# Moving a paired transpose load, splitting a weight load, issuing rows earlier and re-ordering one product in a two-phase hybrid encoder kernel

### What is the reference?

```
h = rms_norm(x) @ w_in -> u | v | g | z | xBC | dt          # x: 34 tiles of 128 tokens x 1024
a_out = u * (W_s @ layer_norm(v) + b) * silu(g)             # mixed inside chunks of 128 tokens, 8 heads
xBC = silu(causal_conv(xBC)); y = ssd_scan(x, dt, A, B, C)  # 16 heads of 64, state 128
b_out = rms_norm((y + x * d_skip) * silu(z))
out = rms_norm(x + [a_out | b_out] @ w_out)
```

### Which lines change?

Four edits. In the first phase, `mix(0)` of blocks 1 to 8 comes behind the x product of head 1. In block 0, `h_row` of tiles 8 to 11 is issued at heads 1 to 4 (before: 2 to 5), and `x_in` of tiles 12, 13, 14, 15 at heads 4, 5, 5, 6 (before: 5, 6, 7, 7). `sp_half(1)` leaves the end of the first phase and comes in the second phase behind `sp_aT(0)`, `sp_xr(0)` and `sp_rfl(2)`. `Wo` is loaded in two steps, the second behind `x_decayed(1)`. The z blocks of block 1 are spread over tiles 0 to 3 as 2, 2, 1, 1 (before 2, 2, 2, 0).

```diff
@@ pe_project
+                def mix(h):
                     pe.wait_ge(*xh_done(m))
...
                     mix_full.inc(ins)
+
+                for h in range(8):
+                    block(Wx, CO[XS[h][0]], ld_wx[CO[XS[h][0]] // 2], x_full)
+                    if m > 0 and h == 1:
+                        mix(0)
+                    if h == 1:
+                        pe_actot(m, wait_ring())
+                    if h == 3:
+                        pe_agT(m, wait_ring())
+                    block(Wg, h, ld_wg[h // 2], g_full)
+                    block(Wu, h, ld_wu[h // 2], u_full)
+
+                    if m == 0 or h > 0:
+                        mix(h)
@@ sp_project
-                    if 2 <= h < 6 and m + 2 < NB and h - 2 < ntil(m + 2):
+                    if 1 <= m and 2 <= h < 6 and m + 2 < NB and h - 2 < ntil(m + 2):
                         h_row(4 * (m + 2) + h - 2)
-                        if 1 <= m and m + 3 < NB and h - 2 < ntil(m + 3):
+                        if m + 3 < NB and h - 2 < ntil(m + 3):
                             x_in(4 * (m + 3) + h - 2)
-                    if m == 0 and h >= 5:
-                        for i in ([h - 5] if h < 7 else [2, 3]):
+                    if m == 0:
+                        if 1 <= h < 5:
+                            h_row(7 + h)
+                        for i in ([], [], [], [], [0], [1, 2], [3], [])[h]:
                             x_in(12 + i)
...
             st_a(8, 7)
-            sp_half(1)
@@
+        def z_of(t):
+            if t < 4:
+                return [(1, zb) for zb in ((2, 3), (4, 5), (6,), (7,))[t]]
+            return [(t // 4 + 1, 2 * (t % 4) + b) for b in range(2) if t < 32]
@@ pe_scan (and act_scan, with silu_z)
-                if t < 32 and t != 3:
-                    m, zb = (1, 2 * t + 2) if t < 3 else (t // 4 + 1, 2 * (t % 4))
-                    z_block(m, zb, P, read_P, 0)
-                    z_block(m, zb + 1, P, read_P, 1)
+                for m, zb in z_of(t):
+                    z_block(m, zb, P, read_P, zb % 2)
@@ pool_scan
-            for c in range(4):
+            def wo_part(c):
                 ld_wo[c // 2].inc(nc.gpsimd.dma_start(out=Wo[:, 4 * c:4 * c + 4, :], in_=wod[4 * c:4 * c + 4].rearrange("k p n -> p k n")))
+
+            wo_part(0)
+            wo_part(1)
             x_decayed(0)
             for t in range(36):
...
                 if t + 1 < 34:
                     x_decayed(t + 1)
+                if t == 0:
+                    wo_part(2)
+                    wo_part(3)
@@ sp_scan
                 if t == 0:
+                    sp_half(1)
                     ld_nf.inc(nc.sync.dma_start(out=nf_bc[:], in_=nfw.partition_broadcast(128)))
```

More of the change, by code:

```diff
@@ L1726, in act_scan @@
                     final(t - 2)
-                if t < 32 and t != 3:
-                    m, zb = (1, 2 * t + 2) if t < 3 else (t // 4 + 1, 2 * (t % 4))
+                for m, zb in z_of(t):
                     silu_z(m, zb, R0)
-                    silu_z(m, zb + 1, R0)
                 if 1 <= t < 35:
```

### What did one profiled run look like?

One profiled execution on the slowest core, in us unless ns is written; L12 is line 12 of the kernel. 1 busy time (PEld: TensorE's weight loads), 2 busy tenths in 40 slices (PEclk: granted clock), 3 DMA queues, 4 the chain that ended last, 5 costly groups with the idle time before them and its releaser, 6 DMA issues.

```text
span 1141.1 us, 22748 instructions; the slowest of 8 cores (1126.8 to 1141.1 us)
## 1 busy us (share of the span) xinstructions
PE 1077.9 (94%) x6744; PEld 556.0 (49%) x6744; DVE 938.6 (82%) x1382; ACT 678.2 (59%) x1200; POOL 372.2 (33%) x321
## 2 busy tenths in 40 slices
PE   5998899999999999999999679999999999999986
PEld 4443444444444444444456334555555555555553
DVE  3588888988888898968898648888888888889886
ACT  5675748475574846546565445666666666666642
POOL 4513424233242333424435322222222222222350
PEclk9999999999999999999999879999999999999999
DMA  7999873545454453534782875656566777666754
GB/s 222 247 159 185 218 209 106 175 135 139 159 141 159 124 168 111 150 97 106 181 190 95 211 214 133 205 145 199 161 183 153 201 182 200 161 168 176 176 186 130
DMA packets 215894, 190.03 MB, mean 167 GB/s; under 512 B 87745, under 2 KB 190189, under 8 KB 213566
## 3 DMA queue, kind: packets, MB, share of 16 engines
q1 hardware_dynamic: 198766, 171.80, 54.2%
q0 software_dynamic: 17008, 16.78, 9.5%
HBM read 114.78 MB, written 70.41 MB: 162 GB/s over the span
## 4 chain that ended last, share of the span: by engine, by line
PE 80%; DVE 6%; ACT 4%; issue 4%; DMA 3%; SPq 1%; DVEq 0%; ACTq 0%; POOL 0%; POOLq 0%
PE R L687 28%; PE MO L1602 10%; PE MO L1593 10%; PE R L1494 8%; PE R L648 5%; PE R L649 5%; DVE acc L1035 3%; PE R L1515 2%; DMA XF<-rd 1%; PE R L1526 1%; PE R L1549 1%; PE R L1536 1%; PE R L1552 1%; PE R L1583 1%; PE MO L721 1%
## 5 line engine op out<-in xcount | busy, mean ns | idle before, releaser
L1035 DVE SCALAR_TENSOR_TENSOR acc<-raw,cst,acc 128x512 f32<-128x512 bf16 (+1 forms) x324 | 300.0, 928 | 47.3 <-ACT raw L843 19.1
L1156 POOL TENSOR_TENSOR aTr<-mx,ug 128x512 bf16<-128x512 f32 (+1 forms) x72 | 90.0, 1249 | 336.6 <-DVE mx L1064 302.2
L687 PE MATMUL R<-xT,Wx 128*128 128x512 bf16 (+1 forms) x864 | 192.5, 368 | 4.8 <-ACT raw L843 3.1
L1865 POOL TENSOR_TENSOR hTf<-hTf,cdp 128x1024 f32<-128x1024 f32 x31 | 59.0, 1903 | 320.1 <-ACT hTb L1683 320.1
L835 ACT ACTIVATE acc<-R,cst 128x512 f32<-128x512 f32 (+1 forms) x108 | 81.2, 752 | 110.8 <-PE R L687 109.6
L687 PE MATMUL R<-xT,Wg 128*128 128x512 bf16 (+1 forms) x576 | 130.7, 370 | 4.9 <-DVE VagA L944 4.1
L1593 PE MATMUL MO<-Wo,aT 128*128 128x512 bf16 x544 | 131.5, 386 | 0.7 <-DVE XR L1781 0.7
L687 PE MATMUL R<-xT,Wu 128*128 128x512 bf16 (+1 forms) x576 | 129.2, 367 | 0.0
L1602 PE MATMUL MO<-Wo,bT 128*128 128x512 bf16 x544 | 126.8, 379 | 0.0
L687 PEld LDWEIGHTS R<-xT,Wx 128*128 128x128 bf16 x864 | 79.6, 98 | 81.4 <-issue 5.9
L1676 ACT ACTIVATE Mt<-R 128x512 bf16<-128x512 f32 x136 | 77.0, 596 | 61.1 <-PE R L1515 60.8
(11 more groups left out here) (249 smaller groups left out, 1913.7 us busy)
## 6 DMA issues: line engine op xcount, KB each, us to landing
XF<-xp SPq DMA_DIRECT2D x32, 512.0 KB, 5.1
XR<-xp SPq DMA_DIRECT2D x32, 512.0 KB, 4.6
yp<-XR SPq DMA_DIRECT2D x32, 512.0 KB, 5.3
actd<-actb SPq DMA_DIRECT2D x96, 128.0 KB, 2.5
aT<-atd SPq DMA_DIRECT2D x17, 512.0 KB, 5.9
atd<-aTr SPq DMA_DIRECT2D x64, 128.0 KB, 3.5
xtd<-xT SPq DMA_DIRECT2D x8, 1024.0 KB, 7.6
xT<-xtd SPq DMA_DIRECT2D x8, 1024.0 KB, 6.6
```

The costliest lines, as they stand in the source:

```text
L687: ins = nc.tensor.matmul(P[:, 0:T], lhsT=W[:, kk, c * 128:(c + 1) * 128], rhs=X[:, kk, 0:T], start=(kk == 0), stop=(kk == 7))
L1035: ins = nc.vector.scalar_tensor_tensor(out=A, in0=src, scalar=cwb[:, p, k:k + 1], in1=A, op0=ALU.mult, op1=ALU.add)
L1156: aT_ready.inc(nc.gpsimd.tensor_tensor(out=aTr[h % 4][:, 0:T], in0=mx[:, h % 2, 0:T], in1=ug[h % 2][:, 0:T], op=ALU.mult))
L1865: hdec_ready.inc(nc.gpsimd.tensor_tensor(out=H, in0=H, in1=cd, op=ALU.mult))
```

### How long did it take before?

| | |
|---|---|
| median of 3 runs | 1143.58 us (1143.54 to 1167.55) |
| profiled execution | 1142.43 us, span of its slowest core 1141.1 us |
| spans of cores 0 to 7 | 1130.6, 1141.0, 1126.8, 1136.3, 1130.6, 1141.1, 1128.3, 1137.3 us |
| mean granted TensorE clock, cores 0 to 7 | 0.989, 0.985, 0.990, 0.988, 0.990, 0.983, 0.992, 0.985 |

### What happened to the run time?

Slower: a run takes 0.9% more time than it did.

| | before | after |
|---|---|---|
| median | 1144.21 us | 1157.13 us |
| ratio after / before | | 1.009, 95% interval [1.0057, 1.0123] |
| profiled execution | 1142.43 us | 1147.42 us |
| spans of cores 0 to 7 | | 1138.8, 1145.0, 1137.1, 1144.7, 1146.4, 1135.2, 1144.0, 1142.5 us |

The medians hold all runs; the ratio leaves out those in which the cores of one die ran at a lower clock, and the others lie between 1147.4 and 1159.5 us for the change, so its profiled execution is the fastest of them. The change made the kernel slower: 0.9% of 1144 us is 10 us, of which the two profiled executions, 1142.43 and 1147.42 us, show half.

What follows compares the result with a forecast made beforehand. TensorE, 94% busy, was taken to bound the kernel; gains of 5.5 + 4.5 + 2.5 + 6.5 = 19 us on core 5, taken as 17 because the slowest core counts, gave 1126.5 us, 8 in 10 between 1119 and 1136.

Steps and rivals of the forecast that it cites:

- Block 0: an h row stored one head sooner: Block 0: TensorE's 4.11 us wait for decay rows and 1.4 us of slow clock go; all 5.5 us back.
- Block 0: the loads of x for block 3 one head sooner: Block 0: hides ScalarE's wait for x, 3 us of TensorE idle, plus an estimated 1.5 us of clock.
- Blocks 1 to 8: the mixing product behind an x product: Blocks 1 to 8: an x product put ahead covers TensorE's 4.5 us of mixing-bank waits; 2.5 us counted.
- Passage between the phases: Between phases: TensorE's 8.23 us wait for tile 2's rows goes, 2.5 left for the pair; 5.5 won, 1 of clock.
- Half of `Wo` later: Passage: with the rows ahead, it ends TensorE's 8.23 us wait for tile 2's rows; no size of its own.
- The strongest case against: Passage and block 0: late pair costs 8 us, then a Wo wait; VectorE swallows gains; about 1142 us, no chance given.

### Why was the prediction wrong?

The forecast was 1126.5 us, 17 us won. Measured: ratio 1.009, about 10 us lost. The main cause is the move of the pair load (`sp_half(1)`) into the second phase: the transposing load of the second pair of tiles started about 8 us later behind the end of the first phase, and while the bytes of `Wo` were already moving. Its issue took 9.3 to 23.0 us instead of 4.9 to 9.1, and TensorE waited 4.8 to 20.2 us for it (11.3 in the mean), where it had waited 7.1 for the rows of tile 2. With the pair load alone put back the ratio fell from 1.009 to 1.0029; with all of `Wo` issued later instead, behind the transpose, it fell to 0.9972.

The second cause is in block 0, where the early loads of x and stores of h delayed the last weights. With the pair load put back the ratio was still 1.0029, 95% interval 1.0013 to 1.0044. With these loads and stores put back instead, TensorE's waits for weights fell from 9.2 us to 0.8 in the mean and the first phase ended at 627.0 us instead of 631.3; the ratio of that kernel, 1.0066, is by itself not clear of 1.009.

The parts, from ratios to the kernel before on the same chip: the mixing product alone 0.9985; with the pair load and the block 0 edits each put back in turn 1.0029 and 1.0066. So the block 0 edits cost about 0.0044 of 1143 us, 5 us, and the pair load with the split of `Wo` about 0.0081, 9 us; with 1.7 won that makes 12.6 lost, against 10 measured. The intervals reach 0.0016 to 0.0044 to either side, so the 5 and the 9 may each be off by 2 to 5 us. Both also hold the spread of the z blocks, and the 5 the split of `Wo`.

Point by point:

- *Block 0: an h row stored one head sooner frees VectorE's row buffer, and TensorE's wait for the decay rows goes with its slow clock, 5.5 us in all.* Failed twice. The wait was sized on core 5, which had the most of it (4.1 us; 3.0 in the mean), and only 0.9 of it went: 2.1 stayed, nearly the same on every core. And what came behind was not looked at: the last slices of the weights, issued by GpSimd at 42 to 47 us, landed late already before the change, and two cores waited 2.5 and 3.7 us for them. A TensorE that comes sooner meets them sooner.
- *Block 0: the loads of x for block 3 one head sooner end ScalarE's wait, 3 us and 1.5 of clock.* TensorE's wait for ScalarE's result did go (1.5 us in the mean, 3.1 on core 5, to none). The price was left out of the sum: loads of 0.5 MB each moved ahead in a stretch whose DMA engines were full (9 tenths busy from 29 to 114 us on core 5 before). The last slice of `Wu` landed 75.2 us after its issue instead of 65.2, and TensorE waited 9.2 us in the mean for weights, plus slow clock behind it. With the x loads alone put back it landed after 68.7 us, the waits were 2.9, and the first phase ended 5.6 us sooner, at 625.7.
- *Blocks 1 to 8: the mixing product behind an x product, 2.5 us of the 4.5 us of waits for its PSUM bank.* This came as forecast: the 4.5 went and 2.1 came back at the PSUM ring, and alone the edit gave about 1.7 us, with an interval that just reaches none.
- *Passage between the phases: 6.5 us won, with 2.5 us of wait left for the pair.* This is the step that failed most. That the pair would land later and that the product of its B and C rows needs it just there was seen; the size was 2.5 us for a measured 11.3. Two things were missed. The rows of tile 2 are issued only after a semaphore of tile 0's decay products, so the pair load behind them inherited that wait: its transpose began 4.0 to 4.8 us after the tail product (the end of the first phase) before and 11.7 to 13.3 after. And its duration was taken as fixed, though it depends on what moves beside it. On core 4 the pair had landed at 638.2 us (628.37 plus 9.8) with 10.1 us in hand before the product that needs it (648.24); in the change it landed at 671.1, 12.6 us late.
- *Half of `Wo` later helps to free the rows of tile 2.* The runs speak against it: with the pair load put back and `Wo` still split, the wait for the rows was 7.0 us in the mean, as before (7.1). It is the order on SyncE's queue that removed that wait: with the pair load ahead of the rows again, in the second phase, it was back with 7.1.
- *The strongest case against had the pair's transpose so late that TensorE waits 8 us for it, then a wait for the second half of `Wo`, and block 0's gains swallowed by VectorE, with the time staying at about 1142 us.* The first part came, with 11.3 us. TensorE waited for `Wo` on no core of the change, and what took block 0's gains were late weights and not VectorE. The time came out about 12 us above that case.

The spread of the z blocks over tiles 0 to 3 went into no sum. In the kernel before, all eight cores stand for 1.98 us in tile 3, which had no z block, and with the spread none does; core 4, before:

```profile
690.98 0.39 PE L1526 MATMUL R<-VS,Mt 128*128 128x64 bf16 x8 [1.98 <-DVE bT L1757]
```

The stretch from the first `out_b` to the end took 0.9 to 1.2 us less in all kernels that had the spread, 461.8 to 462.1 in the mean for 463.0, and 463.1 with the mixing product alone; the spread was not run alone. Nor was a kernel with the mixing product, the spread and `Wo` late, but block 0 as before, to which these parts point.

The Trainium skill (DMA: Bandwidth & Descriptors, section Queues, rings and completion order) says that each DMA engine takes turns, packet by packet, between the queues that have work for it, and its section SWDGE vs HWDGE vs iDMA that transfers started by different engines end up on the same 16 DMA engines and interleave. Both stalls here agree with it: GpSimd's weights landed 10 us later when SyncE's loads of x and stores of h moved ahead (6.5 of it gone with the x loads put back), and SyncE's transpose took up to 23.0 us with `Wo` issued by GpSimd some 6 us ahead of it, but at most 9.2 with `Wo` issued 4.0 us behind. How far the transpose's own way of working adds to that no run here separates.

### What carries over to other kernels?

Before moving a transfer ahead, list what else is in flight and who needs it next: in a stretch where the DMA engines are full, 1.5 to 2 MB moved forward are time taken from something else, here from the last weights. Before moving one back behind another on the same queue, add three numbers: the waits that the other one has in front of it, the slack that the moved one has at its user on the slowest core, and its duration beside the traffic it will now meet. A wait removed is worth at most what lies between it and the next resource that is just in time, and where the slowest core is timed, size each term on all cores, not on the one the page shows.

### What was not expected of the hardware?

The issue of one 640 KB transposing load held SyncE's queue for 4.7 to 23.5 us depending on when it was issued beside the 4 MB of `Wo` on another queue: 4.8 to 9.2 us with `Wo` issued 4.0 us behind it, 4.9 to 9.1 with `Wo` 1.4 to 2.6 behind, 5.3 to 13.4 with the first 2 MB 0.2 to 0.3 behind, and 9.3 to 23.0 with the first 2 MB 5.3 to 7.8 ahead. Within one execution of the change it varies from core to core by as much as between kernels. The spread of the passage over the cores moved with it (40.4 to 48.6 us before, 42.2 to 56.9 after, 42.8 to 46.7 with `Wo` late), so the slowest core was hit harder than the mean. In the last of these the mean span of the cores, over the runs that the ratio uses, was 1137.1 us against 1136.6 of the kernel before on that chip, yet the slowest core's was 1142.4 against 1144.6: the change with `Wo` late saves nothing on the mean core, and what it may win (its interval just reaches none) is a smaller spread.
